# Masked product for the decay differences, three-pass keys and values, and transposes in two groups, in a one-core Mamba-2, cross-attention and mixture-of-experts layer

**Profiler page.** The page is one execution under the profiler, slowest core; times in us unless marked ns, Lnnn a source line. Parts: engine busy times, 40 slices in busy tenths (PEclk is TensorE's granted clock), DMA queues, the critical chain, the costliest instruction groups (busy, mean ns, idle before and its releaser), DMA issues.

```text
span 1305.9 us, 15255 instructions
## 1 busy us (share of the span) xinstructions
PE 1202.3 (92%) x6094; PEld 625.1 (48%) x6094; DVE 386.2 (30%) x742; ACT 249.3 (19%) x394; POOL 18.8 (1%) x33
## 2 busy tenths in 40 slices
PE   6999998989899999899999988899999988899995
PEld 5998775868744343333333333334433333333431
DVE  5885577441431211112211111121211111112112
ACT  6553225342321111001101010001101010001102
POOL 1000210000000000000000000000000000000000
PEclk9999999989999999999999999989999999999998
DMA  8455113372789999999999999999999999999993
GB/s 309 163 194 193 65 65 129 129 310 77 274 355 418 428 428 427 431 428 428 430 428 429 429 427 431 428 427 429 427 429 428 429 429 428 429 393 424 432 425 136
DMA packets 55076, 454.26 MB, mean 348 GB/s; under 512 B 6332, under 2 KB 6500, under 8 KB 30468
## 3 DMA queue, kind: packets, MB, share of 16 engines
q1 hardware_dynamic: 54864, 453.74, 83.8%
q10 hardware_dynamic: 180, 0.07, 0.0%
HBM read 452.74 MB, written 1.05 MB: 347 GB/s over the span
## 4 chain that ended last, share of the span: by engine, by line
PE 55%; DMA 39%; DVE 3%; issue 1%; ACT 1%; DVEq 0%; SPq 0%; ACTq 0%
DMA ring<-in_moe_w_down 39%; PE ps L811 13%; PE ps L840 12%; PE ps L532 3%; PE ps L533 3%; PE ps L534 3%; PE ps L623 2%; PE ps L547 2%; PE ps L548 2%; PE ps L549 2%; PE ps L784 2%; PE ps L850 1%; PE ps L627 1%; PE ps L520 1%; PE ps L608 1%
## 5 line engine op out<-in xcount | busy, mean ns | idle before, releaser
L840 PE MATMUL ps<-ring,wring 128*64 128x512 f32 x1024 | 231.0, 597 | 55.4 <-DMA ring<-in_moe_w_down 54.2
L811 PE MATMUL ps<-ring,wring 128*64 128x512 f32 x1024 | 223.3, 594 | 0.0
L840 PEld LDWEIGHTS ps<-ring,wring 128*64 128x64 f32 x1024 | 69.6, 137 | 204.3 <-issue 119.1
L928 ACT ACTIVATE wring<-ps 128x512 f32<-128x512 f32 (+1 forms) x105 | 52.9, 520 | 531.1 <-PE ps L811 436.3
L1543 DVE COPY wring<-ps 128x512 f32<-128x512 f32 x32 | 22.1, 692 | 405.7 <-PE ps L811 405.7
L811 PEld LDWEIGHTS ps<-ring,wring 128*64 128x64 f32 x1024 | 72.0, 137 | 139.7 <-issue 139.7
L1551 DVE TENSOR_TENSOR wring<-ps,bguT 128x512 f32<-128x512 f32 x64 | 44.0, 688 | 310.7 <-PE ps L822 310.7
L811 PE MATMUL ps<-mid,wring 128*64 128x512 f32 x512 | 117.5, 613 | 4.3 <-DVE wring L1557 2.5
L811 PEld LDWEIGHTS ps<-mid,wring 128*64 128x64 f32 x512 | 37.7, 141 | 73.8 <-issue 73.8
L928 ACT ACTIVATE ysb<-ps 128x512 f32<-128x512 f32 x32 | 19.1, 598 | 266.2 <-PE ps L840 266.2
L784 PEld LDWEIGHTS ps<-wring 128*128 128x128 f32 x480 | 55.8, 191 | 23.5 <-issue 23.5
(11 more groups left out here) (256 smaller groups left out, 1268.8 us busy)
## 6 DMA issues: line engine op xcount, KB each, us to landing
ring<-in_moe_w_gate_up SPq DMA_DIRECT2D x64, 2048.0 KB, 22.1
ring<-in_moe_w_down SPq DMA_DIRECT2D x64, 2048.0 KB, 25.5
mid<-in_moe_w_gate_up SPq DMA_DIRECT2D x32, 2048.0 KB, 23.2
wring<-in_moe_w_gate_up SPq DMA_DIRECT2D x16, 2048.0 KB, 26.1
hs<-in_moe_w_gate_up SPq DMA_DIRECT2D x16, 2048.0 KB, 27.6
wring<-in_ssd_w_in SPq DMA_DIRECT2D x10, 2048.0 KB, 8.4
wring<-in_xa_w_kv SPq DMA_DIRECT2D x4, 2048.0 KB, 8.3
wring<-in_ssd_w_out SPq DMA_DIRECT2D x4, 2048.0 KB, 7.7
```

Source lines behind the costliest of these rows:

```text
L811: last = mm(ps[a][SLOTS * half:SLOTS * (half + 1), :], xs[:, m, c % 2, :], w[:, kk, c0:c0 + 512], start=s + kk == 0, stop=s + kk == GP)
L840: last = mm(ps[D_BANK][SLOTS * half:SLOTS * (half + 1), :], act[:, k, :], w[:, kk, 512 * half:512 * (half + 1)], start=k == 0, stop=k == K ...
L928: return nc.scalar.activation(out_, in_, func, **kw)
```

**Old kernel.**

| quantity | value |
|---|---|
| time of the profiled execution | 1307.91 us |
| its span | 1305.9 us |
| TensorE busy | 1202.3 us (92%) |
| VectorE busy | 386.2 us (30%) |
| ScalarE busy | 249.3 us (19%) |
| HBM read | 452.74 MB |
| chain that ended last | PE 55%, DMA 39%, VectorE 3% |

**Task.**

```python
def ssd_chunked_scan(x, dt, a, b_in, c_in):          # 256 tokens, 2 chunks of 128, 4 groups of 8 heads
    ...
    a_cum = jnp.cumsum(da, axis=-1)
    causal = jnp.tril(jnp.ones((L, L), dtype=bool))
    decay = jnp.exp(jnp.where(causal, a_cum[..., :, None] - a_cum[..., None, :], -jnp.inf))
    cb = jnp.einsum('bclgn,bcsgn->bcgls', cc, bc)
    y_diag = jnp.einsum('bcgls,bcgjls,bcsgjp->bclgjp', cb, decay, xd)
    ...
def memory_cross_attention(h, mem_n, w_q, w_kv, w_o):
    q = (h @ w_q).reshape(...)
    kv = mem_n @ w_kv                                # 256 x 1024 times 1024 x 2048
    ...                                              # softmax(q k) v
    return o @ w_o
def reference(...):                                  # one layer
    h = x + ssd_mixer(rms_norm(x), ...)              # w_in, conv, scan, gated norm, w_out
    h = h + memory_cross_attention(rms_norm(h), rms_norm(mem), ...)
    h = h + moe_ffn(rms_norm(h), ...)                # top 4 of 32 experts, all weights are read
    return rms_norm(h)
```

**Modification.** The decay differences of a step, which were a product of ones with a masked tensor made by GpSimd per step, followed by eight subtractions on VectorE, are now one product per half of an operand `lrow` (VectorE, one small operation per step) with `rall` (GpSimd, once per chunk), and a second product with the identity that adds a large negative number above the diagonal. ScalarE takes the exponential from PSUM. For this the sums of decays are also formed transposed, in eight more small float32 products, and earlier. Keys and values become three-pass products, so w_kv's four pieces and the normed memory are rounded and split too; two of their quarters move between the steps. The 32 transposes of the scan's output are cut in two groups, the second behind the first block of the output projection. Queries, probabilities, values and several rounded operands change places, and the first expert loads change order.

```diff
-        KV_FILL = (2, 1, 1, 1, 1, 1, 1, 1)
+        KV_FILL = (2, 2, 0, 2, 1, 1, 1, 1)
+        KV_SPLIT = {0: ((11, 0),), 1: ((11, 1),), 2: ((12, 0),), 5: ((12, 1),)}
+        KV_REST = {0: ((11, 0),), 2: ((11, 1),), 3: ((12, 0),), 6: ((12, 1),)}
...
             for n in range(3, len(pieces)):
                 if n == W_O:
                     sp.wait_ge(wo_ps, 6)
-                    for s in (2, 3, 0):
-                        load_gate_up(sp, 0, 0, s)
+                    load_gate_up(sp, 0, 0, 3)
+                    load_gate_up(sp, 0, 0, 0)
+                if n == W_O + 1:
+                    sp.wait_ge(sc_ps, XH)
+                    load_gate_up(sp, 0, 0, 1)
...
-            for i in range(2 * GROUPS):
-                g, c = i // 2, i % 2
-                if i >= 2:
-                    pool.wait_ge(prep_ps, i - 1)
-                a = dta[:, c, HPG * g:HPG * (g + 1)]
-                nc.gpsimd.tensor_tensor(du[:, i % 2, :, :], tri.unsqueeze(1).to_broadcast([P, HPG, P]),
-                                        a.unsqueeze(2).to_broadcast([P, HPG, P]), ALU.mult).then_inc(du_ok, 1)
+            for c in range(TC):
+                nc.gpsimd.tensor_tensor(rall[:, c, :, :], by8[:, :].unsqueeze(2).to_broadcast([P, HPG, P]),
+                                        acx[:, c, :].unsqueeze(1).to_broadcast([P, HPG, P]),
+                                        ALU.mult).then_inc(rall_ok, 1)
...
                 for b in range(2):
-                    mm(ps[2 + b][:, :], ones, du[:, i % 2, 4 * b:4 * b + 4, :], start=True, stop=True)
+                    mm(ps[2 + b][:, :], lrow[:, i % 2, :], rall[:, c, 4 * b:4 * b + 4, :], start=True, stop=False)
+                    mm(ps[2 + b][:, :], diag, above.unsqueeze(1).to_broadcast([P, 4, P]), start=False, stop=True)
...
                     for k in range(4 * (quarter % 2), 4 * (quarter % 2) + 4):
-                        last = mm(bank[:, :], memT[:, k, P * half:P * (half + 1)], w[:, k, :],
-                                  start=k == 0, stop=k == KD - 1)
+                        mm(bank[:, :], mh[:, k, rows], wh, start=k == 0, stop=False)
+                        mm(bank[:, :], mh[:, k, rows], wl, start=False, stop=False)
+                        last = mm(bank[:, :], ml[:, k, rows], wh, start=False, stop=k == KD - 1)
...
-            for j in range(8):
+            def u_transposes(first, end):
+                for j in range(first, end):
...
+            pe.wait_ge(exp_ok, 8)
+            u_transposes(0, 4)
...
+                    if kh == 0 and n == 0 and t == 0:
+                        u_transposes(4, 8)
...
             for i in range(2 * GROUPS):
-                act_.wait_ge(diff_ok, i + 1)
-                fn(mt[:, i % 2, :, :], mt[:, i % 2, :, :], ACT.Exp).then_inc(exp_ok, 1)
+                act_.wait_ge(prep_ps, i + 1)
+                if i >= 2:
+                    act_.wait_ge(main_ps, i - 1)
+                for b in range(2):
+                    last = fn(mt[:, i % 2, 4 * b:4 * b + 4, :], ps[2 + b][:, :].rearrange("p (h l) -> p h l", h=4), ACT.Exp)
+                last.then_inc(exp_ok, 1)
...
-                for j in range(HPG):
-                    hcol = HPG * g + j
-                    last = v.tensor_scalar(mt[:, i % 2, j, :], ps[2 + j // 4][:, P * (j % 4):P * (j % 4 + 1)],
-                                           acm[:, c, hcol:hcol + 1], 0.0, ALU.subtract, ALU.min)
-                last.then_inc(diff_ok, 1)
+                if i + 2 < 2 * GROUPS:
+                    group_row(i + 2)
...
+                for n, half in KV_REST[i]:
+                    w_lo(n, half)
...
-            for i in range(2 * GROUPS):
+            for i in range(4):
+                u_norm(i)
+            w_lo(W_OUT, 1)
+            for j in range(4):
+                uT_rest(j)
+            for i in range(4, 2 * GROUPS):
+                u_norm(i)
+            w_lo(W_OUT + 1, 0)
+            for j in range(4, 8):
+                uT_rest(j)
```

More of the change, by code:

```diff
@@ L102, in build @@
         xr = part(wring, 6144, 8192, r="p (k s) -> p k s", k=KD)
-        memT = part(mid, 2048, 4096, r="p (k s) -> p k s", k=KD)
+        vv = part(mid, 0, 2048, r="p (t n) -> p t n", t=TC)
         kT = part(mid, 4096, 6144, r="p (k s) -> p k s", k=KD)
@@ L116, in build @@
         xz = part(hi_ring, 4096, 6144, r=x3, k=KD), part(sq_lo, 0, 2048, r=x3, k=KD)
-        xq = part(hi_ring, 0, 2048, r=x3, k=KD), part(act_lo, 4096, 6144, r=x3, k=KD)
-        xo = part(hi_ring, 0, 2048, r=x3, k=KD), part(hi_ring, 2048, 4096, r=x3, k=KD)
+        mem_hl = part(hi_ring, 2048, 4096, r=x3, k=KD), part(hi_ring, 6144, 8192, r=x3, k=KD)
+        xq = part(sq_lo, 0, 2048, r=x3, k=KD), part(act_lo, 4096, 6144, r=x3, k=KD)
+        xo = part(hi_ring, 6144, 8192, r=x3, k=KD), part(hi_ring, 4096, 6144, r=x3, k=KD)
         uT = part(ring, 12288, 16384, r="p (k s) -> p k s", k=16)
@@ L126, in build @@
         mt = part(ring, 20480, 22528, r="p (b h l) -> p b h l", b=2, h=HPG)
-        du = part(ring, 22528, 24576, r="p (b h l) -> p b h l", b=2, h=HPG)
+        rall = part(lo_ring, 6144, 8192, r="p (c h l) -> p c h l", c=TC, h=HPG)
         dtT = part(ring, 16384, 16640)
@@ L132, in build @@
         xn0 = part(ring, 4096, 6144, r="p (t n) -> p t n", t=TC)
-        states = part(sq, 0, 2048, r="p (g n) -> p g n", g=GROUPS)
         xn2 = part(sq, 0, 2048, r="p (t n) -> p t n", t=TC)
-        qT = part(sq, 0, 2048, r="p (k s) -> p k s", k=KD)
+        qT = part(ring, 6144, 8192, r="p (k s) -> p k s", k=KD)
         g_ffn = part(sq, 0, D)
@@ L138, in build @@
         lgT = part(sq, 1280, 1536)
-        pr = part(ring, 6144, 8192, r="p (t h m) -> p t h m", t=TC, h=XH)
+        pr = part(sq, 0, 2048, r="p (t h m) -> p t h m", t=TC, h=XH)
         prT = part(mid, 4096, 6144, r="p (h c s) -> p h c s", h=XH, c=2)
@@ L154, in build @@
         ysb = sb("ysb", [P, 512])
+        state = ysb
+        diag, above = part(lo_ring, 3840, 3968), part(lo_ring, 3968, 4096)
         cst = sb("cst", [P, 4, P])
         ident, tri, stri, ones = (cst[:, n, :] for n in range(4))
-        wdt = sb("wdt", [P, KD, HEADS])
+        wdt_f, wdt_at = big("wdt", KD * HEADS)
+        wdt = part(wdt_f, 0, KD * HEADS, r="p (k h) -> p k h", k=KD)
+        lrow = nc.alloc_sbuf_tensor_at("lrow", [P, TC, P], F32R, offset=wdt_at)
+        by8 = sb("by8", [P, HPG])
+        ingrp = sb("ingrp", [P, GROUPS])
         wrt = sb("wrt", [P, KD, NE])
@@ L173, in build @@
         dec = sb("dec", [P, 2, HEADS])
-        aneg = sb("aneg", [P, HEADS])
+        aneg = part(ring, 10752, 10784)
         ssu = sb("ssu", [P, 8])
@@ L186, in build @@
         rank = sb("rank", [P, TC, NCOL + 4])
+        acx = rank[:, :, 0:P]
+        nacx = mask4
         iota_i = sb("iota_i", [P, 2 * SLOTS], I32)
@@ L213, in build @@
                              "dec_ok"))
-        (du_ok, prep_ps, diff_ok, cb_ok, exp_ok, mt_ok, main_ps, st_ok, xde_ok, y_read, u_ok, ssu_ok, kv_ps,
+        acx_ok, rall_ok, l_ok = sem("acx_ok"), sem("rall_ok"), sem("l_ok")
+        (prep_ps, cb_ok, exp_ok, mt_ok, main_ps, st_ok, xde_ok, y_read, u_ok, ssu_ok, kv_ps,
          kv_sb, stdu, un_ok, ut_ps, ut_hi, ut_lo, wo_ps, h_ok) = (
-            sem(n) for n in ("du_ok", "prep_ps", "diff_ok", "cb_ok", "exp_ok", "mt_ok", "main_ps", "st_ok",
+            sem(n) for n in ("prep_ps", "cb_ok", "exp_ok", "mt_ok", "main_ps", "st_ok",
                              "xde_ok", "y_read", "u_ok", "ssu_ok", "kv_ps", "kv_sb", "stdu", "un_ok", "ut_ps",
@@ L256, in build @@
         KV_BANK = (0, 1, 0, 1, 0, 1, 0, 7)
-        KV_FILL = (2, 1, 1, 1, 1, 1, 1, 1)
+        KV_FILL = (2, 2, 0, 2, 1, 1, 1, 1)
+        KV_SPLIT = {0: ((11, 0),), 1: ((11, 1),), 2: ((12, 0),), 5: ((12, 1),)}
+        KV_REST = {0: ((11, 0),), 2: ((11, 1),), 3: ((12, 0),), 6: ((12, 1),)}
+        KV_REST = tuple(KV_REST[i] if i in KV_REST else () for i in range(2 * GROUPS))
+        KV_SPLIT = tuple(KV_SPLIT[i] if i in KV_SPLIT else () for i in range(2 * GROUPS))
         def used(n):
@@ L269, in used @@
             return (q_ps, 2 * (n - W_Q) + 2) if n < W_O else (wo_ps, 9 + n - W_O)
-        SPLIT = (1, 2, 3, 4, 5, 6, 7, 8, 9, 13, 14, 15, 16, 18, 19, 20, 21)
+        SPLIT = tuple(range(1, 22))
         even, odd = ((lo_ring, 2), (lo_ring, 3)), ((lo_ring, 1), (hi_ring, 0))
@@ L279, in build @@
         early = (uth, 0), (uth, 1)
-        HI_AT = (early, even, over_zs, even, over_zs) + (even, odd, even, odd) + 4 * late_
-        HI_FREE = ((), (), (), ((u_ps, 6),) * 2, ((u_ps, 8),) * 2, ((u_ps, 10),) * 2, (), ((z_ps, 1), (z_ps, 2)), ((z_ps, 3), (z_ps, 4)), (), (),
-                   ((wo_ps, 1),) * 2, ((wo_ps, 2),) * 2, ((wo_ps, 5),) * 2, ((wo_ps, 6),) * 2,
+        kv_hi = (((uth, 0), (sq_lo, 0)), ((uth, 1), (uth, 0)), ((sq_lo, 0), (uth, 1)))
+        over_xd = (act_lo, 4), (act_lo, 5)
+        HI_AT = ((early, even, over_zs, even, over_zs) + (even, odd, even, odd) + kv_hi + 2 * late_ + (over_xd,) +
+                 2 * late_)
```

(142 more changed lines are left out.)

33 lines of the change are left out of this document (15 added, 18 removed).

**Outcome.** Change in run time: -0.26%.

The changed kernel takes 1305.97 us (median of 20 runs, 1302.56 to 1309.31), the kernel before 1309.74 us (20 runs, 1307.17 to 1312.38): ratio 0.9974, 95% interval 0.9965 to 0.9982, so 3.8 us by the medians, where 8 us were forecast. The trace of the changed kernel is of a run of 1308.96 us, near the top of its runs, with a span of 1307.0 us; that of before is of 1307.91 us. So the two traces say where time went, and the ratio says how much.

The account below looks back on a forecast made before the run. TensorE was taken to bound the kernel to about 363 us, then the expert stream on DMA. Terms -16.7 + 2 + 6 + 2.5 - 2 gave about -8 us: 1301 us, range 1293 to 1307.

Parts of the forecast that it names:

- TensorE sets the time up to the attention's output projection, and the end follows it: Up to about 363 us TensorE, busy throughout the scan, sets the time; then the expert stream fills the DMA engines.
- TensorE sheds 16.7 us of work: Keys quarters save 4.7 us, values quarters 5.6 us, prep decay products 6.4 us over eight steps; together 16.7 us.
- Stalls in the scan of 6 us, the worst at step 2, and 2.5 us on the first quarters: Scan steps waiting on VectorE cost 6 us, worst at uncovered step 2; first quarters awaiting their weights' remainder cost 2.5 us.
- The sums moved ahead cost 2 us: The eight transposed sums of decays add an estimated 2 us to TensorE's work.
- Two groups of transposes bring 2 us net: Behind the scan, the projection awaits half the transposes and two remainders fewer, with one quarter less cover: 2 us net.
- Strongest way to a slower end, VectorE and ScalarE as the bound of the scan: Eight more half pieces to round each; serial remainders add some 23 us, ending near 1313 us; chance of slower 0.08.

**Why the prediction was right in direction and wrong in size.**

**Main cause.** The kernel became faster because TensorE has less to do ahead of the expert stream (8.9 us less busy time by the two profiles): keys and values in three fast passes, and a prep of four fast passes. It gained only 0.26% (3.8 us by the medians) and not the 8 us that were forecast, mainly because step 2 of the scan's steps 0 to 7 was left without one of the sixteen blocks (quarters) of keys and values that cover TensorE's waits. TensorE waits there 2.8 us for VectorE and then runs some 7 us at the lower of its two clock levels (granted clock 0.50, 1.2 of 2.4 GHz). With one quarter moved to that step the kernel takes 1298.45 us (ratio to before 0.9920 against 0.9974, 7.1 us), and the last scan starts 5.9 us earlier. With the wait merely filled by useless products it takes 1302.06 us (0.9932), and the last scan starts 3.1 us earlier; so the clock is more than half of that cost.

Point by point:

- *TensorE sets the time up to the attention's output projection, and the end follows it.* Right for the two kernels: it is 943.7 and 943.3 us from that projection's last matmul to the end. In the traces of the experiments it is 940.4 to 943.8 us, so the end follows to within some 3 us.
- *TensorE sheds 16.7 us of work.* The spacing of the passes was right: 0.12 us at 256 and 0.23 us at 512 columns, four passes of a prep in 0.94 us. TensorE is busy only 8.9 us less, as it is slow in part of the time; with the quarter moved it is busy 1188.5 us, 13.8 us less, where the forecast, with 2 us for the added sums, comes to 14.7 us.
- *Stalls in the scan of 6 us, the worst at step 2, and 2.5 us on the first quarters.* This is the step that failed. The waits themselves were overestimated: 4.7 us in four places, 2.8 us of it at step 2 as foreseen, and none in front of the first quarters. But the sum had no term for the low clock behind waits. The scan took 70.4 us instead of 68.0 us before; by the terms it should have been 0.5 us shorter. The clock behind step 2 alone costs 3.1 us. Another stretch of 3.8 us, the first prep and what follows it, ran at clock 0.57, behind waits of 1.04, 0.48 and 1.66 us, where the kernel before waited 1.04, 0.48 and 0.80 us and kept clock 1.00. No experiment removed it; its cost is an estimated 1.6 us. That leaves some 2 us of the scan unexplained.
- *The sums moved ahead cost 2 us.* The first prep started 4.6 us later. The extra 2.6 us are VectorE held up by GpSimd: two operations that take 0.28 us each took 1.3 and 1.9 us while GpSimd's two new products ran. With GpSimd held back by one z result, TensorE's wait of 2.7 us vanished and the kernel took 1304.08 us (0.9953). The prediction does not mention GpSimd, whose total falls by 11 us. The Trainium skill, in "SBUF — State Buffer", section "SBUF: two separate sides", describes the port pair that the two engines share as an exclusive lock kept for a whole instruction; the trace agrees, as GpSimd's products ended at about 128.2 and 130.1 us and the two VectorE operations at 128.3 and 130.1 us.
- *Two groups of transposes bring 2 us net.* Right within the noise by itself: on the kernel before they bring 0.13% (ratio 0.9987, 0.9977 to 0.9996). The wait of 3.6 us, which is TensorE's for VectorE, is gone from between the transposes, but in the changed kernel one of 4.0 us stands behind the first group, and the projection's first block then runs 6 us at clock 0.50. Filling that wait gave 2.6 us in the trace (1302.94 us, 0.9942). Again the clock was the missing term. The kernel before had a stretch of 2.4 us at clock 0.50 at the same place, so not all of it is new.
- *Strongest way to a slower end, VectorE and ScalarE as the bound of the scan.* It did not come: with a quarter in every step, the waits left in the scan are 2.1 us in three places. (By the numbers given for it, 23 us against 16.7 us, it would have ended near 1315 us and not 1313 us.)

The missed terms, 3.1, 2.6 and 2.6 us and the estimate of 1.6 us, make 9.9 us. The stalls were put 3.8 us too high (8.5 us against 4.7 us), which by luck hid part of that. So 6.1 us are accounted for. By the medians the forecast was off by 4.2 us, by the two traces by 9.3 us, as the changed kernel's span is 1.1 us longer there and not 8.2 us shorter. In the changed kernel's trace the stretch from the attention's transposes to the end of its output projection took 80.7 us, with a clock of 0.77 from 285 to 300 us, where the same code took 77.5 and 77.6 us in the traces with GpSimd held back and with the wait at step 2 filled, with a clock of 0.89 there. The kernel before had 0.77 there as well. How much of the clock is lost there from run to run is left open.

**What to carry to other kernels.**

Where filler work is handed out between steps, no step whose partner engines need the cover may go without: here one empty step cost 5.9 us, in a change that gained 3.8 us. When summing waits of TensorE, look in the trace for what the clock takes behind them; a missing cover with a wait of 2.8 us cost 5.9 us, while a wait of 2.7 us elsewhere cost only itself. And where GpSimd gets a new job, look at which VectorE operations run in the same microseconds, even if its total falls.

**What the runs showed of the hardware.**

- Behind waits of 2.8 and 4.0 us the granted clock was 0.50 for about 7 and 6 us, though TensorE was busy. Behind a single wait of 2.68 us, which ended at 133.7 us, it stayed at 1.00. Behind three waits of 1.04, 0.48 and 1.66 us, between 140.3 and 145.2 us, it was 0.57 over 3.8 us. Useless products in the waits of 2.8 and 4.0 us kept it at 1.00, with no change in when the work itself could start (172.25 against 172.20 us, 228.70 against 228.55 us). The Trainium skill, in "TensorE: Matmul & The Clock Gate", section "HAM oscillation — how this bites in real kernels", tells of such a pattern behind waits for data. The traces agree for the waits of 2.8 and 4.0 us, here waits for VectorE or, for the second, one that the profile puts down to no engine; behind the wait of 2.68 us the pattern did not appear.
- A VectorE `tensor_scalar` of 128 x 128 on SBUF that takes 0.28 us took 1.3 and 1.9 us beside a GpSimd product, while an operation that reads PSUM and SBUF in the same window (0.43 us at 126.45 us) was no slower than its twin before GpSimd started (0.42 us).
